# Layer norms of a 2+2 layer network on one core: token means first, five centring parts, three first chunks

## The edit

In all norms but `emb` TensorE does the token means first, and the spread-out means behind them in the place of six `keep_warm` products. The mean is subtracted in five parts of 1, 1, 2, 2 and 2 tiles instead of four of 2 tiles; only the first part comes before the multiplication by the spread, the others between the multiplications. In `emb` the means go to another accumulator bank, TensorE sums the squares of the first four tiles itself, and VectorE adds only the last four. Stages behind a norm take their first three chunks tile by tile instead of two, all but the queries of the attention (`FIRST_Q`).

```diff
--- before.py
+++ after.py
@@ -56,7 +56,12 @@
 ALPHA = float(4.0 ** 0.25)
 LN_EPS = 1e-5
 SLOTS = 4
-FIRST = 2
+EMB_SQUARES = 4
+FIRST = 3
+FIRST_Q = 2
+CENTRE_PARTS = ((0, 1), (1, 2), (2, 4), (4, 6), (6, 8))
+CENTRES = len(CENTRE_PARTS)
+CENTRE_OF = [c for c, (first, end) in enumerate(CENTRE_PARTS) for _ in range(first, end)]
 AHEAD = 2
 CHUNK = HALF_F * P
 QT = (112, 96, 64)
@@ -436,6 +441,7 @@
     out_bank = (4, 5, 6, 7)
     mix_bank = lambda s: s if s < 4 else s % 2
     carry = slice(LOGIT_ROW - HD, LOGIT_ROW - HD + LOGIT_ROWS)
+    mean_bank = lambda name: 3 if name == "emb" else 4
     norm_stages = [x[0] for x in norms if x[0] != "emb"]
     behind_norm = {a.next.name for a in stages if a.name in norm_no and a.next}
     acc = lambda bank, T: ps[:, bank, 0:T]
@@ -537,12 +543,12 @@
                 last = x_products(st, slot, k, bank)
             last.then_inc(chunk_used, 1)
 
-        def first_chunks(st):
-
-            pe.wait_ge(w_lo_done, st.n0 + FIRST)
+        def first_chunks(st, count=FIRST):
+
+            pe.wait_ge(w_lo_done, st.n0 + count)
             for k in range(KD):
                 pe.wait_ge(x_ready, KD * x_of[st.name] + k + 1)
-                for j in range(FIRST):
+                for j in range(count):
                     last = x_products(st, (st.n0 + j) % SLOTS, k, j)
                     if k == KD - 1:
                         last.then_inc(chunk_used, 1)
@@ -641,7 +647,7 @@
             started = []
 
             def means(tile, first=False, last=False):
-                return nc.tensor.matmul(acc(4, T), ones_d, tile[:, t], start=first, stop=last)
+                return nc.tensor.matmul(acc(mean_bank(name), T), ones_d, tile[:, t], start=first, stop=last)
 
             def token_means(tile, col, last=False):
 
@@ -653,26 +659,33 @@
 
             if name == "emb":
 
-                pe.wait_ge(xc_done, 4 * n)
                 for k in range(KD):
                     pe.wait_ge(y_done, k + 1)
                     ins = means(r[:, k, :], k == 0, k == KD - 1)
                 ins.then_inc(mean_done, 1)
+                for k in range(EMB_SQUARES):
+                    pe.wait_ge(sq_done, KD * n + k + 1)
+                    token_means(sq[:, k, :], 4)
                 pe.wait_ge(emb_squares, 1)
                 ins = token_means(sums[:, 1, :], 4, True)
             else:
                 pe.wait_ge(sums_done, norm_stages.index(name) + 1)
-                means(sums[:, 0, :], first=True)
                 token_means(sums[:, 0, :], 0)
                 token_means(sums[:, 1, :], 4)
 
                 pe.wait_ge(acc_free, by_name[name].u0 + by_name[name].units)
-                means(r[:, KD - 1, :], last=True).then_inc(mean_done, 1)
                 token_means(r[:, KD - 1, :], 0)
                 pe.wait_ge(sq_done, KD * (n + 1))
                 ins = token_means(sq[:, KD - 1, :], 4, True)
             ins.then_inc(stat_done, 1)
-            keep_warm(6)
+            if name == "emb":
+                keep_warm(6)
+            else:
+
+                if n:
+                    pe.wait_ge(xc_done, CENTRES * n)
+                means(sums[:, 0, :], first=True)
+                means(r[:, KD - 1, :], last=True).then_inc(mean_done, 1)
             pe.wait_ge(rstd_done, n + 1)
             for m, c in enumerate(starts):
                 ins = nc.tensor.matmul(ps[:, 6, c - starts[0]:c - starts[0] + P], rstd_t[:, m:m + 1].broadcast_to([P, P]),
@@ -739,8 +752,8 @@
 
             def query(s):
                 if s == 0:
-                    first_chunks(st)
-                if s >= FIRST:
+                    first_chunks(st, FIRST_Q)
+                if s >= FIRST_Q:
 
                     from_x(st, s // SLOTS, s % SLOTS, two_banks(s), st.u0 + s - 1)
 
@@ -1187,7 +1200,7 @@
             if name == "emb":
 
                 for k in range(KD):
-                    act.wait_ge(xc_done, 4 * n + k // 2 + 1)
+                    act.wait_ge(xc_done, CENTRES * n + CENTRE_OF[k] + 1)
                     nc.scalar.activation(sq[:, k, :], r[:, k, :], ACT.Square).then_inc(sq_done, 1)
             act.wait_ge(stat_done, n + 1)
             if name == "emb":
@@ -1683,42 +1696,40 @@
             t = slice(tok0(T), TOK)
             nt = len(token_starts(T))
 
-            def centre(k):
-
-                mean = acc(4, T).unsqueeze(1).broadcast_to([P, 2, T])
-                V.tensor_tensor(r[:, k:k + 2, t], r[:, k:k + 2, t], mean, ALU.subtract).then_inc(xc_done, 1)
-
-            dve.wait_ge(mean_done, n + 1)
+            def centre(c):
+
+                k, end = CENTRE_PARTS[c]
+                mean = acc(mean_bank(name), T).unsqueeze(1).broadcast_to([P, end - k, T])
+                V.tensor_tensor(r[:, k:end, t], r[:, k:end, t], mean, ALU.subtract).then_inc(xc_done, 1)
+
             if name == "emb":
-                for k in range(0, KD, 2):
-                    centre(k)
-
-                for k in range(2, KD, 2):
-                    dve.wait_ge(sq_done, KD * n + k + 2)
-                    link(V.tensor_tensor(sq[:, 0:2, :], sq[:, 0:2, :], sq[:, k:k + 2, :], ALU.add))
-                V.tensor_tensor(sums[:, 1, :], sq[:, 0, :], sq[:, 1, :], ALU.add).then_inc(emb_squares, 1)
+                dve.wait_ge(mean_done, n + 1)
+                for c in range(CENTRES):
+                    centre(c)
+
+                for k in range(EMB_SQUARES + 1, KD):
+                    dve.wait_ge(sq_done, KD * n + k + 1)
+                    part = sq[:, EMB_SQUARES, :] if k == EMB_SQUARES + 1 else sums[:, 1, :]
+                    link(V.tensor_tensor(sums[:, 1, :], part, sq[:, k, :], ALU.add))
+                dve.sem_inc(emb_squares, 1)
             else:
-                centre(0)
-
                 ns = norm_stages.index(name)
                 dve.wait_ge(msq_done, ns + 1)
                 V.tensor_tensor(var_t[:, 0:nt], ps[:, 5, 4:4 + nt], msq[:, 0:nt], ALU.subtract).then_inc(var_ready, 1)
             dve.wait_ge(std_done, n + 1)
             V.reciprocal(rstd_t[:, 0:nt], std_t[:, 0:nt]).then_inc(rstd_done, 1)
             if name != "emb":
-                centre(2)
-                centre(4)
+                dve.wait_ge(mean_done, n + 1)
+                centre(0)
             dve.wait_ge(spread, n + 1)
-            dve.wait_ge(xc_done, 4 * n + 3)
             v = version.get(name, 0)
             for k in range(KD + 1):
-                if k == 2 and name != "emb":
-                    centre(6)
-                if k == 6:
-                    dve.wait_ge(xc_done, 4 * n + 4)
                 if k < KD:
+                    dve.wait_ge(xc_done, CENTRES * n + CENTRE_OF[k] + 1)
                     V.scalar_tensor_tensor(r[:, k, t], r[:, k, t], par[:, C_G + KD * n + k:C_G + KD * n + k + 1],
                                            acc(6, T), ALU.mult, ALU.mult).then_inc(xn_done, 1)
+                    if name != "emb" and k < KD - 1 and CENTRE_OF[k + 1] != CENTRE_OF[k]:
+                        centre(CENTRE_OF[k + 1])
                 if k and kind == "x":
                     c = C_B + KD * n + k - 1
                     dve.wait_ge(x_hi_done, KD * v + k)
```

## The computation

```python
def layer_norm(x, g, b):
    xf = x.astype(jnp.float32)
    mu = jnp.mean(xf, axis=-1, keepdims=True)
    xc = xf - mu
    var = jnp.mean(xc * xc, axis=-1, keepdims=True)
    y = xc * lax.rsqrt(var + LN_EPS) * g.astype(jnp.float32) + b.astype(jnp.float32)
    return y.astype(x.dtype)
...
x = layer_norm(DEEPNORM_ALPHA * x + 0.5 * swiglu(x, ffn_w_in[layer, 0], ffn_w_out[layer, 0]),
               ln_g[layer, 0], ln_b[layer, 0])
...
def second_block(...):
    h = jnp.concatenate([meta (16 tokens), x], axis=1)      # 272 tokens from here on
    h = layer_norm_2(h, ln_emb_g, ln_emb_b)
    for l in range(DEPTH):
        h = hybrid_layer(h, ...)          # mix, norm, SwiGLU, norm
    return h[:, N_META:]
```

## Baseline

| what | value |
|---|---|
| time, median of 3 runs | 1784.18 us (1782.37 to 1784.32) |
| the profiled execution: its own time / its span | 1784.5 us / 1782.7 us |
| TensorE busy | 1740.0 us, 98% of the span |
| VectorE busy | 1251.1 us, 70% |
| ScalarE busy | 978.3 us, 55% |
| chain that ended last, by engine | PE 91%, DVE 5%, ACT 3%, issue 1% |
| DVE subtraction of the mean, 2 tiles (L1689) | 44 of them, median 680 ns |
| last product of `out0` starts to first product of `rg` starts | 197.36 to 204.11 us |
| the same from `out3` over both norms to `mix0`: ready spread of `out3` to first product | 1088.51 to 1107.13 us |
| one tile from `x_lo` to the next (first norm, VectorE) | 0.79 us |
| starts of two products of 256 columns, one behind the other | 0.12 us apart |

### One profiled run, no edit

One profiled execution on the slowest core, in us unless ns is written; L12 is line 12 of the kernel. 1 busy time (PEld: TensorE's weight loads), 2 busy tenths in 40 slices (PEclk: granted clock), 3 DMA queues, 4 the chain that ended last, 5 costly groups with the idle time before them and its releaser, 6 DMA issues.

```text
span 1782.7 us, 33321 instructions
## 1 busy us (share of the span) xinstructions
PE 1740.0 (98%) x11768; PEld 1578.0 (89%) x11768; DVE 1251.1 (70%) x2187; ACT 978.3 (55%) x1708; POOL 0.2 (0%) x4
## 2 busy tenths in 40 slices
PE   8999998999999999999899998999999999999998
PEld 7888998888899888888788888889999998888887
DVE  6776789777664776677777766768666567787765
ACT  5564595655355555466565534565434354565543
POOL 0000000000000000000000000000000000000000
PEclk9999999999999999999999998999999999999999
DMA  6565365466545666434456652433556534346662
GB/s 222 187 206 195 119 199 170 147 186 208 187 134 174 191 188 207 147 120 126 162 163 187 204 188 71 131 116 122 165 176 195 173 107 129 113 136 194 188 204 87
DMA packets 76638, 290.77 MB, mean 163 GB/s; under 512 B 9345, under 2 KB 11649, under 8 KB 76545
## 3 DMA queue, kind: packets, MB, share of 16 engines
q1 hardware_dynamic: 76544, 289.50, 51.1%
HBM read 288.42 MB, written 1.05 MB: 162 GB/s over the span
## 4 chain that ended last, share of the span: by engine, by line
PE 91%; DVE 5%; ACT 3%; issue 1%; DMA 0%; SPq 0%; ACTq 0%; DVEq 0%
PE psum L517 33%; PE psum L518 17%; PE psum L509 12%; PE psum L511 11%; PE psum L510 11%; PE psum L649 1%; PE psum L758 1%; DVE r_sq L1689 1%; DVE wlo L1525 1%; PE psum L644 1%; PE psum L596 1%; PE psum L881 1%; ACT whi L1064 1%; PE psum L888 1%; PE psum L860 0%
## 5 line engine op out<-in xcount | busy, mean ns | idle before, releaser
L1525 DVE TENSOR_TENSOR wlo<-raw,whi 128x1024 fp32r<-128x1024 f32 (+3 forms) x496 | 645.3, 1309 | 289.7 <-ACT whi L1064 288.7
L517 PE MATMUL psum<-x_split,whi 128*128 128x512 f32 x1760 | 618.5, 395 | 5.7 <-DVE x_split L1560 3.4
L1064 ACT ACTIVATE whi<-raw 128x1024 fp32r<-128x1024 f32 (+3 forms) x496 | 548.8, 1119 | 39.9 <-PE psum L511 21.3
L518 PE MATMUL psum<-x_split,wlo 128*128 128x256 f32 x1760 | 494.3, 281 | 0.0
L517 PEld LDWEIGHTS psum<-x_split,whi 128*128 128x128 f32 x1760 | 331.2, 188 | 84.2 <-issue 3.5
L509 PE MATMUL psum<-x_split,whi 128*128 128x272 f32 (+1 forms) x1184 | 346.7, 293 | 4.4 <-DVE x_split L1725 4.4
L511 PE MATMUL psum<-x_split,wlo 128*128 128x272 f32 (+1 forms) x1184 | 338.4, 286 | 0.0
L510 PE MATMUL psum<-x_split,whi 128*128 128x272 f32 (+1 forms) x1184 | 337.7, 285 | 0.0
L518 PEld LDWEIGHTS psum<-x_split,wlo 128*128 128x128 f32 x1760 | 331.6, 188 | 0.0
L517 PE MATMUL psum<-h_split,whi 128*128 128x512 f32 x770 | 272.1, 397 | 0.0
L509 PEld LDWEIGHTS psum<-x_split,whi 128*128 128x128 f32 x1184 | 223.6, 189 | 14.5 <-issue 8.6
(11 more groups left out here) (227 smaller groups left out, 1670.5 us busy)
## 6 DMA issues: line engine op xcount, KB each, us to landing
raw<-w_in SPq DMA_DIRECT2D x264, 512.0 KB, 3.5
raw<-w_out SPq DMA_DIRECT2D x96, 704.0 KB, 4.3
raw<-w_mix SPq DMA_DIRECT2D x44, 512.0 KB, 3.6
raw<-w_rg SPq DMA_DIRECT2D x25, 512.0 KB, 4.0
raw<-w_q SPq DMA_DIRECT2D x24, 512.0 KB, 3.5
raw<-w_mixo SPq DMA_DIRECT2D x16, 576.0 KB, 3.7
raw<-w_kv SPq DMA_DIRECT2D x16, 512.0 KB, 3.6
raw<-w_rg_out SPq DMA_DIRECT2D x8, 640.0 KB, 4.0
```

What stands on the lines that cost most here:

```text
L517: nc.tensor.matmul(ps[:, bank, :], whi[slot][:, w], split, start=start, stop=False)
L518: return nc.tensor.matmul(part(bank, 0), wlo[slot][:, w], split[:, 0], start=False, stop=stop)
L1064: nc.scalar.activation(whi[slot][:, 0:cols], raw[slot][:, 0:cols], ACT.Copy).then_inc(w_hi_done, count)
L1525: V.tensor_tensor(wlo[slot][:, 0:cols], raw[slot][:, 0:cols], f(whi[slot][:, 0:cols]), ALU.subtract).then_inc(w_lo_done, 1)
```

## On the chip

| kernel | median, us | lowest to highest |
|---|---|---|
| before | 1783.73 | 1782.37 to 1784.65 (6 runs) |
| changed | 1799.08 | 1797.6 to 1800.12 (6 runs) |

A forecast was written before the change was run, and what follows sets the result against it. TensorE bounds the kernel (98% busy), but in norms the statistics and VectorE's release of tiles set the end. Terms 2.7 + 0.4 + 1.5 + 0.25 + 2.8, about 7.7 us, gave 1776.5 us, between 1770.5 and 1781.0.

The forecast's parts named there:

- the gain of an interleaved third chunk in eight stages behind norms: In eight stages, three chunks per tile fill VectorE's release steps, so the third chunk ends some 1.6 us earlier.
- Chunk 0 is finished about 0.5 us later: Behind norms, chunk 4 waits on chunk 0, leaving about 0.9 us gain each in in1, in3, in5, perhaps 0.4 in in4.
- 1.5 us of slack: Behind the second norm, chunk 4's accumulator came free at 330.5, 1.5 us before TensorE would want it.
- The gain in kv: The kv stage should keep 1.5 us of gain.
- The 0.25 us of the queries: The queries stage should keep 0.25 us of gain.
- The reordered norm: In the norms, the first tile comes about 0.8 us earlier, the eighth only 0.25 us.
- The double norm: Squares no longer idle TensorE for 5.33 us; spread 3.5 us earlier, about 2.8 reaching the end of mix0's waits.
- The strongest way to a slower kernel: Chunk 0's later end delays ScalarE and VectorE in eight stages, double-norm clock falls: some 4 us, 1788 us; slower 0.03.

## Afterwards

### Why the prediction was wrong

The forecast was 1776.5 us, 7.7 us faster than before; measured were 1799.08 us, against 1783.73 us for the kernel before: 15.3 us slower. The main cause is the third chunk taken tile by tile: with two first chunks everywhere and all else changed the kernel took 1783.9 us, the same as before (ratio 1.0004), and with three first chunks alone, nothing else changed, 1802.9 us. The cost has two parts, of about 7 and 8 us.

**The stage in2, which I had not priced.** The prediction counted the gain of an interleaved third chunk in eight stages behind norms, and never asked which other stage calls the same routine. In2, the first half of a feed-forward layer, follows the stage kv directly. There is no norm in which its third chunk could be prepared, so TensorE stood 4.40 us until VectorE's subtraction for that chunk was done, its clock was at 0.50 (1.2 GHz) for about 6 us from there, and the fourth chunk, which ScalarE rounds only after evicting chunk 0, was 2.06 us late. With two chunks in in2 alone the kernel took 1791.9 us, 7.2 us less, and in the traces the stretch from the norm ahead of kv to the end of in2's layer took 239.3 instead of 249.0 us. Thirty unused products in the wait kept the clock at 1.00 there and gave 2.6 us of this stretch back in the trace, about a quarter of the 9.7; but the median of that kernel, 1798.7 us, was no better than the 1799.1 us of the changed one, so for the whole kernel this gain is not shown. The Trainium skill, page "TensorE: Matmul & The Clock Gate", section "Part 1: The HAM clock gate", says that the array's clock depends on how busy the engine has been recently; both traces agree, as the same products ran at 0.50 behind the idle time and at 1.00 behind fillers.

**"Chunk 0 is finished about 0.5 us later", of which the prediction let 0.9 us of gain remain in each of in1, in3 and in5.** The direction was right, the size and the sum were not. The first rounding of weights on ScalarE that hangs on the end of chunk 0 began 14.14 us behind the norm's first product instead of 13.26, 0.9 us later. I had let 1.5 us of slack absorb it once, at chunk 4's accumulator. But the delay goes round again: in in1 TensorE waited 0.84 us for the accumulator and 0.78 us for a later chunk's `wlo` (the prepared low part of the weights), so the stretch lost 0.6 us where I had 0.9 us of gain. The same pair of waits stands in in3 and in5; in4 waited 1.79 us for the product of an eviction, the recurrent stage rg 2.32 us for a convolved input, both mix stages 2.1 us for a chunk.

Between the kernels with three and with two chunks behind the norms, 1791.9 and 1783.9 us, lie 8.0 us, kv's gain already taken off. That it is the interleaved order that costs, and not the third chunk's products, is shown: the same products, with the third chunk's moved into VectorE's gaps and behind the eighth tile, let ScalarE start at 13.28 us and took 1781.8 us instead of 1791.9. By what way it costs is shown only in part. TensorE's waits account for less than half: in the traces they add up to 41.6 us in the kernel of 1791.9 us, to 38.2 in that of 1783.9 and to 39.9 in that of 1781.8. The rest goes with the clock, which the prediction had priced in the double norm alone: the mean granted clock of the runs was 0.986, 0.991 and 0.992, which over the span is 24.6, 15.7 and 14.2 us of missing clock (an estimate of the most it can cost). Which wait sets off which fall of the clock stays open. In the stretch of the queries and the attention, whose code and waits are the same in the changed kernel and in that of 1791.9 us, the clock stayed at 1.00 behind a wait of 1.58 us in the one and fell to 0.50 behind the same wait in the other; that made 1.3 us.

**The gain in kv, 1.5 us**, was right: with in2 put back, the stretch of kv and in2 was 1.6 us shorter than before. The 0.25 us of the queries did not come: 142.26 us against 142.22.

**The reordered norm** (token sums first, and one tile's mean subtracted ahead of the first multiplication), of which I expected 0.8 us at the first tile and 0.25 at the eighth, gave 0.6 and 0.0. The subtractions that once ran while VectorE waited for the spread now stand between multiplications. In the last norm, where every tile's multiplication is on the path to the output, that costs: ScalarE ended its last tile 9.97 us behind the norm's first product instead of 9.33, and the span ended 0.25 us later behind the last product of weights (12.42 us instead of 12.17), in every kernel that has the new order. I had put that at nothing.

**The double norm**, the largest term with 2.8 us, gave none in the end: with two first chunks everywhere and all else changed, the stretch of the double norm and the mix stage behind it took 150.15 us against 149.86. The idle 5.33 us went, but the means ended 0.4 us later, since the norm ahead releases its last tiles later in the new order, and the clock fell all the same, to 0.54 and then 0.50: in the changed kernel the 24 new token products took 3.97 us, and the last sum began 15.6 us behind the first product of the norm ahead, against 15.7 before. Undoing this part alone cost 3.4 us (1787.3 against 1783.9 us), near my 2.8, but by luck: of that, TensorE's wait ahead of the means in the old accumulator bank is 3.0 us (3.60 against 0.62 us before), and only the new order of the norm ahead makes that wait. The bank and the squares were not undone one by one. I had assumed that filled idle time keeps the clock, and had no row to show it.

The strongest way to a slower kernel, which I priced at some 4 us and put at 3% or less, was the later end of chunk 0 in eight stages and a falling clock in the double norm. Both happened, but they are half of the loss, the clock fell outside the double norm as well, and in2 was not in it.

### What to carry to other kernels

When a constant of a shared routine changes, list every caller and ask for each what has been prepared when it starts; the one caller without a norm ahead cost about as much as all the others. Work interleaved tile by tile delays the end of the first piece while it brings the last one forward; where other engines wait for the first piece, put the extra products into the gaps and behind, not between. Work moved out of a wait is not saved: see whether the last tile comes earlier, not the first. And before a difference of 1 or 2 us is put down to a wait, compare the granted clock of the two stretches: here it made 1.3 us where code and waits were the same.

### What the runs showed of the hardware

Filling a gap with products does not always keep the clock. In the changed kernel TensorE had run products of 272 columns with waits of about 0.35 us between them, was idle for 0.99 us, and then ran token products of width 1; the clock went to 0.54 in a stretch of 2 us in which it was busy for the whole of it. The norms of 272 tokens with the new order did the same in some traces. In the kernel with two first chunks everywhere it was at the norm behind mix0, where 24 such token products stand at the front and TensorE had no wait over 0.15 us in the 7 us ahead:

```profile
1234.00:1236.00 2.00, 2.00 (x20) 2.00 (x20) 1.07 (x1) 0.40 (x1) 0.00 (x0) 0.99 0.32 131
1236.00:1238.00 2.00, 2.00 (x7) 1.54 (x7) 0.34 (x2) 1.42 (x3) 0.00 (x0) 0.50 0.78 242
```

The first multiplication then came 6.02 us behind the norm's first product instead of 4.71 us in the same norm of the changed kernel, where the clock stayed. TensorE shows as busy for the whole of both rows, and the clock is 0.99 in one and 0.50 in the other: where the profile shows no idle time, the granted clock still has to be read.
